# A hybrid decoder block on eight cores: new order of MLA's opening block, causal mask added by TensorE, two score pairs in every block, and one program instead of three

### What does this kernel compute?

```
h = rmsnorm(x)
cq, ckv, kr, gate_mla, gq, gk, gv, gk_low, gate_gla, merge_a, merge_b = split(h @ w_in)
# MLA: 8 heads, 64 + 32 query and key features, 64 value features
q = rmsnorm(cq) @ w_uq ;  k_nope, v = rmsnorm(ckv) @ w_ukv ;  rope on q's 32 and on kr
sc = (q_nope . k_nope + q_rope . k_rope) * 96 ** -0.5
sc = where(kpos <= qpos, sc, -inf)               # the causal mask
y_a = (softmax(sc) @ v * silu(gate_mla)) @ w_mla_br
# GLA: 4 heads, gated linear attention in chunks, then norm, silu(gate_gla), w_gla_br -> y_b
x = x + (sigmoid(merge_a) * y_a + sigmoid(merge_b) * y_b) @ w_out
x = x + sigmoid(rmsnorm(x) @ w_ple_gate) * rmsnorm(p @ w_ple)
out = rmsnorm(x)
```

### What was edited?

Seven edits, in the words of the code:

1. Block 0 has a unit list of its own, `FIRST`: the four G units come last instead of around S1. Its sine table is made behind S1, and the norms of block 1 (`next_tile`) hang on N units. GpSimd's queue loads wuq, wkr, wkk, wkv and then wMb.
2. SyncE's queue loads the input gain behind the first token tile instead of the fourth.
3. The mask moves to TensorE. `never` holds (tri - 1) * 1e9 in bf16, and in a diagonal step a second product, identity times `never`, adds it to the 128 x 128 corner of each head's scores. VectorE's `mask` and its semaphore are gone; the product with V waits for the exponential itself.
4. `one_set` is gone: every block alternates between two pairs of score banks, and every block but the opening prepares in banks 6 and 7.
5. `SHARE` of N goes from 16 to 9.
6. The three stages' streams are put one after another into one `nc.Block`. What a drain and a meeting of the engines guarded is guarded by `last(...)`: a few waits on the final value of named semaphores. At the program's end only the 42 semaphores of the merge stage are waited for.
7. Two memsets of GLA wait for MLA's last store and stand later, and `sg` lies at another address.

The diff, leading blanks left aside (the streams of all three stages lose one or two levels of indentation):

```diff
-    def drain_pass(eng, name):
-        for n in sorted(signals):
-            v = 0 if known is None else known[1][name].get(n, 0)
-            if v:
-                eng.wait_ge(signals[n].sem, v)
+    def last(eng, *names):
+        for n in names:
+            eng.wait_ge(signals[n].sem, 1 if known is None else known[1][n])
+    def drain(eng, stage):
+        last(eng, *(n for n in sorted(signals) if n.startswith(stage + "_") and signals[n].total))
...
+        never = cst[:, 0:64].bitcast(BF16)
...
+                dve.tensor_scalar(out=never, in0=cst[:, C_TRI:C_TRI + 128], scalar1=-1.0, scalar2=1e9,
+                                  op0=ALU.add, op1=ALU.mult).then_inc(*const_ready.mark("never"))
...
-            TILE_OF = {("L", 0): 0, ("L", 1): 1, ("L", 2): 2, ("K", 0): 3}
+            FIRST = ([("T", t) for t in range(4)] + [("L", c) for c in range(3)] + [("K", 0), ("S", 0), ("K", 1), ("S", 1)] + [("Q", i) for i in range(4)]
+                     + [("R", 0), ("X", 0), ("X", 1)] + [("N", i) for i in range(4)] + [("V", t) for t in range(4)] + [("G", c) for c in range(4)])
+            def next_tile(b, u):
+                return {("N", i): i for i in range(4)}.get(u) if b == 0 else {("L", 0): 0, ("L", 1): 1, ("L", 2): 2, ("K", 0): 3}.get(u)
...
-            SHARE = {"T": 1.0, "L": 5.0, "K": 5.0, "S": 9.0, "G": 5.0, "Q": 9.0, "R": 24.0, "X": 10.0, "N": 16.0, "V": 4.0}
+            SHARE = {"T": 1.0, "L": 5.0, "K": 5.0, "S": 9.0, "G": 5.0, "Q": 9.0, "R": 24.0, "X": 10.0, "N": 9.0, "V": 4.0}
...
-                def one_set(b):
-                    return b % 4 < 1
                 def score_bank(f):
-                    return 0 if one_set(flat[f][0]) else 2 * (f % 2)
+                    return 2 * (f % 2)
...
-                    return (6, 2, 7, 3) if one_set(b - 1) else (6, 7)
+                    return (6, 7)
...
+                def low_read(b):
+                    return q_rot.at(b, 1) if b else gate.at(0)
...
                                 ins = pe.matmul(ps[o][:, c0:512], lhsT=kT[0:96, 2 * i + hh, T * 128:(T + 1) * 128], rhs=qT[b % 2][0:96, 2 * i + hh, c0:512],
-                                                start=True, stop=True)
+                                            start=True, stop=j < 4 * (b % 4))
+                            if j >= 4 * (b % 4):
+                                ins = pe.matmul(ps[o][:, c0:c0 + 128], lhsT=ident[:], rhs=never, start=False, stop=True)
                             ins.then_inc(*score.mark(f))
...
-                            pe.wait_ge(*(masked.at(f) if j >= 4 * (b % 4) else prob.at(f)))
+                        pe.wait_ge(*prob.at(f))
...
-                        for t in range(4):
-                            load(0, t)
+                    load(0, 0)
                         sp.dma_start(out=gin_bc[:], in_=g_in.partition_broadcast(128)).then_inc(*w_at["gin"].mark(0, by=16))
+                    for t in range(1, 4):
+                        load(0, t)
...
-                        pool.dma_start(out=wM[:, :, 640:1152], in_=wi[:, :, 672:1184]).then_inc(*w_at["wMb"].mark(0, by=16))
-                        pool.dma_start(out=wkr[:], in_=kchunks(w_kr)).then_inc(*w_at["wkr"].mark(0, by=16))
                         pool.dma_start(out=wuq[:], in_=kchunks(w_uq)).then_inc(*w_at["wuq"].mark(0, by=16))
+                    pool.dma_start(out=wkr[:], in_=kchunks(w_kr)).then_inc(*w_at["wkr"].mark(0, by=16))
                         pool.dma_start(out=wkk[:], in_=kchunks(w_ukvk)).then_inc(*w_at["wkk"].mark(0, by=16))
                         pool.dma_start(out=wkv[:], in_=kchunks(w_ukvv)).then_inc(*w_at["wkv"].mark(0, by=16))
+                    pool.dma_start(out=wM[:, :, 640:1152], in_=wi[:, :, 672:1184]).then_inc(*w_at["wMb"].mark(0, by=16))
...
-                        def mask(f):
-                            b, i, j = flat[f]
-                            if j >= 4 * (b % 4):
-                                c0 = col0(b, j)
-                                dve.wait_ge(*prob.at(f))
-                                dve.tensor_tensor(out=pT[f % 3][:, :, c0:c0 + 128], in0=pT[f % 3][:, :, c0:c0 + 128], in1=tri[:, 0:2, :],
-                                                  op=ALU.mult).then_inc(*masked.mark(f))
...
+        PREPARED = ("M_pv", "M_h_out", "M_g_out", "M_k_rope", "M_q_rope", "M_proj_cp")
+        STORED = ("M_u_out0", "M_u_out1", "M_u_out2")
+        G_WEIGHTS = ("G_in_wP", "G_in_wml", "G_in_wgl_", "G_in_wo", "G_in_wpl", "G_in_wpg")
...
+                    last(pe, "M_prob", "M_h0_in", "M_g0_in", "M_in_wG0", "M_in_wG1", "M_in_wG2")
+                            if n == 0:
+                                last(pe, "M_den_ln", "M_o_cp")
+                    last(sp, *PREPARED)
+                    last(pool, *PREPARED, *STORED)
+                    last(act, *PREPARED, *STORED)
+                    last(dve, *PREPARED, *STORED)
...
+                    last(pe, "G_ub_done", "G_hu0_in", *G_WEIGHTS)
+                    last(sp, "G_ub_done", "G_u_out0", "G_u_out1")
+                    last(pool, "G_ub_done", "G_u_out0", "G_u_out1")
+                    last(act, "G_ub_done", "G_u_out0", "G_u_out1")
+                    last(dve, "G_ub_done", "G_u_out0", "G_u_out1")
...
+        with nc.Block() as block:
+            @block.tensor
+            def _(pe):
+                for stage in (mla, gla, out_):
+                    stage[0](pe)
```

2092 lines of the change are left out of this document (1045 added, 1047 removed).

### What does the profiler show before the change?

The page is one execution under the profiler, slowest core; times in us unless marked ns, Lnnn a source line. Parts: engine busy times, 40 slices in busy tenths (PEclk is TensorE's granted clock), DMA queues, the critical chain, the costliest instruction groups (busy, mean ns, idle before and its releaser), DMA issues. The chain is left out here.

```text
span 1688.1 us, 26710 instructions; the slowest of 8 cores (1667.7 to 1688.1 us)
## 1 busy us (share of the span) xinstructions
PE 1422.0 (84%) x6984; PEld 641.6 (38%) x6984; DVE 882.6 (52%) x1297; ACT 830.0 (49%) x1186; POOL 425.4 (25%) x569
## 2 busy tenths in 40 slices
PE   3577787888777878869999984999999999999983
PEld 1133333333333333324444432444444444444431
DVE  4757665644776643124555552255555555555553
ACT  3154666778546578934444531243344334433432
POOL 2103231302232212211111111233333333333331
PEclk9677999999888999978889985999999999999996
DMA  9532121110220106059341102312232313231121
GB/s 202 98 83 54 57 54 54 54 54 20 85 55 13 41 10 108 20 98 180 86 118 39 39 26 73 118 45 81 86 103 69 115 54 103 71 113 54 54 55 64
DMA packets 44286, 122.69 MB, mean 73 GB/s; under 512 B 7263, under 2 KB 19824, under 8 KB 41072
## 3 DMA queue, kind: packets, MB, share of 16 engines
q1 hardware_dynamic: 27360, 96.89, 19.4%
q0 software_dynamic: 16784, 24.10, 8.9%
HBM read 102.98 MB, written 33.69 MB: 81 GB/s over the span
## 5 line engine op out<-in xcount | busy, mean ns | idle before, releaser
L593 ACT ACTIVATE pT<-ps 128x1024 bf16<-128x1024 f32 (+1 forms) x320 | 277.9, 892 | 160.8 <-PE ps L381 125.3
L397 PE MATMUL ps<-pT,V 128*128 128x512 bf16 (+3 forms) x640 | 186.6, 368 | 55.0 <-ACT dn L582 21.1
L381 PE MATMUL ps<-qT,kT 96*128 96x512 bf16 (+3 forms) x640 | 181.8, 366 | 41.0 <-ACT pT L593 30.7
L293 PE MATMUL ps<-hT,wreg 128*128 128x512 bf16 (+1 forms) x640 | 167.2, 401 | 21.5 <-DVE hT L645 12.4
L828 PE MATMUL ps<-hTG,wreg 128*128 128x512 bf16 x512 | 134.7, 415 | 1.2 <-DVE qt L1030 1.2
L1398 ACT ACTIVATE sa<-ps 128x512 bf16<-128x512 f32 x128 | 75.9, 593 | 121.0 <-PE ps L1217 71.4
L1217 PE MATMUL ps<-hu,wP 128*128 128x512 bf16 x512 | 122.6, 383 | 10.8 <-PEq L791 10.8
L1268 PE MATMUL ps<-wpg,x1nT 128*128 128x512 bf16 x512 | 119.1, 387 | 9.2 <-ACT x1nT L1418 9.2
L1470 DVE TENSOR_TENSOR t<-ps,sa 128x512 bf16<-128x512 f32 x128 | 85.5, 685 | 72.7 <-PE ps L1222 54.6
L1217 PE MATMUL ps<-wreg,wP 128*128 128x512 bf16 x512 | 121.0, 379 | 0.0
L381 PEld LDWEIGHTS ps<-qT,kT 96*128 96x128 bf16 x640 | 64.4, 101 | 136.6 <-issue 97.7
(11 more groups left out here) (171 smaller groups left out, 2467.5 us busy)
## 6 DMA issues: line engine op xcount, KB each, us to landing
xtP<-x SPq DMA_DIRECT2D x32, 512.0 KB, 4.9
out<-xtP SPq DMA_DIRECT2D x32, 512.0 KB, 3.0
xt<-x SPq DMA_DIRECT2D x16, 512.0 KB, 3.8
hTG<-x SPq DMA_DIRECT2D x16, 512.0 KB, 5.0
hu<-hT SPq DMA_DIRECT2D x8, 1024.0 KB, 4.9
hTG<-hu SPq DMA_DIRECT2D x8, 1024.0 KB, 9.6
hu<-hu SPq DMA_DIRECT2D x4, 2048.0 KB, 12.4
wreg<-hu SPq DMA_DIRECT2D x4, 2048.0 KB, 12.8
```

Of the source, the lines that this page charges most:

```text
L293: ins = pe.matmul(ps[o][0:width, :], lhsT=w[:, k, col:col + width], rhs=hT[:, k, :], start=k == 0, stop=k == 7)
L381: ins = pe.matmul(ps[o][:, c0:512], lhsT=kT[0:96, 2 * i + hh, T * 128:(T + 1) * 128], rhs=qT[b % 2][0:96, 2 * i + hh, c0:512], start=True, ...
L397: ins = pe.matmul(ps[4 + hh][:, c0:512], lhsT=V[:, T, i, hh:hh + 2, :].rearrange("p a d -> p (a d)"), rhs=pT[f % 3][:, hh, c0:512], start= ...
L593: act.activation(out=pT[f % 3][:, :, c0:512], in_=big[:, score_bank(f):score_bank(f) + 2, c0:512], func=AF.Exp, scale=SCALE).then_inc(*pro ...
```

### How long did it take before?

| | us |
|---|---|
| median of three runs (1674.55 to 1807.38) | 1675.42 |
| profiled execution | 1689.62 |
| its span on the slowest core, core 2 | 1688.1 |
| busy in that span: TensorE / VectorE / ScalarE / GpSimd | 1422.0 / 882.6 / 830.0 / 425.4 |
| MLA stage, first score to last product with V | 86.7 to 721.3 |
| GLA stage, first to last product | 733.9 to 1032.9 |
| merge stage, from its first product | 1043.6 |
| mean granted TensorE clock of core 2 | 0.917 |

### Faster or slower?

The edit saved 3.3% of the run time.

| | us |
|---|---|
| changed kernel, median of four runs (1619.68 to 1744.87) | 1620.07 |
| kernel before, beside it (1674.36 to 1807.38) | 1674.99 |
| ratio, 95% interval | 0.9673 (0.9651 to 0.9695) |
| span of the profiled execution, core 4, the slowest | 1618.5 |

Faster by 3.3%, 54.9 us where the forecast had 52.7. All ratios here leave out the executions in which one die, at a lower granted clock, took over 1% longer than the other or the whole took over 1.5% more than the fastest of its kernel; the medians contain them.

The account below looks back on a forecast made before the run. Merge is bound by TensorE and untouched; four uncovered holes and mask waits in attention can shrink. Terms -10.4 - 13.7 - 9.6 - 5 + 4 - 12 - 6 = -52.7 from 1675.4 give 1622 us, range 1600 to 1643.

Parts of the forecast that it names:

- Opening: Start until the first score: with G behind Q, rotary products start at 54.9, first score at 76.3; -10.4 us.
- MLA to GLA: Gap between MLA's last product and GLA's first: TensorE waits only for signals already set, V1 ends earlier; -13.7 us.
- GLA to merge: Gap after GLA's last gate product: TensorE may start the merge at 1034.0 instead of 1043.62; -9.6 us.
- End: After the last norm: each engine drains 42 semaphores instead of 142, a last store remains; -5 us.
- The mask's price: Attention blocks: 256 added mask products on TensorE at 0.061 us each, 15.6 us in all, 2.0 per block.
- Its yield in blocks 2, 3, 6 and 7: Attention blocks 2, 3, 6 and 7: as long as before or a little longer; +4 us in the sum.
- The share of N: Attention blocks: the smaller share only moves rotary units later, one step in 16-step blocks, step 19 to 22 in 32-step ones.
- 16-step blocks: Blocks 0 and 4: mask relief and second score pair shorten them until query loads are late; -6 us each, -12.
- 32-step blocks: Blocks 1 and 5: same relief of VectorE over twice the steps, rotary units later; -3 us each, -6.
- the first rival: Attention blocks give more because VectorE's waits behind the masks sat on the path; 1604 us, chance 0.20.
- the third: GLA runs throttled on both dies, the gap before it being gone; 16 us, 1638 us, chance 0.10.
- the fifth: Merge stage: the die stays at clock 0.81 throughout; +135 us, 1757 us, chance 0.02.

Follow-up runs that it names:

- e5_three_blocks: Changed kernel with its three stages in three blocks again, without the reading of semaphores ahead of each meeting; median 1628.52 us, ratio 0.9735 to the kernel before.
- e1_gain_fourth: Changed kernel with the input gain loaded behind the fourth token tile again and an extra GpSimd drain between GLA and merge; ratio 0.9598 to the kernel before.

### Why was the prediction right, and where it was not?

The total was off by 2 us, and that is in part luck: the opening and the end gave 3.4 and 5.2 less than forecast, the attention blocks and the way from GLA through the merge 9.6 and 2.5 more.

- *Opening, -10.4 forecast, -7.0 measured.* The chain was right: Q follows S1 without a wait for weights, and in the run with the gain in fourth place the rotary products start at 53.6 and the first score comes at 75.2, for 54.9 and 76.3. The step that failed is "the earlier load of the input gain gives nothing, because the load of the first weights runs beside it". I looked at what waits for the gain, not at what its arrival sets off. That cost 3.9 us.
- *MLA to GLA, -13.7.* -12.2 in the gap, -1.3 within GLA: right in the sum.
- *GLA to merge, -9.6.* -8.9 in the gap, and 3.2 us more up to the last norm that I had not counted; on core 4 some 1.2 of them arise in the merge's first 34 us, which begin at a granted clock of 0.50 in both kernels. They are not the meeting's, as said at the table.
- *End, -5.* Nothing. That "each engine drains 142 semaphores" was a cost, and the right one: with GpSimd's DRAIN as long as before, 2.66 us, the tail is 6.71 instead of 9.85, and without that DRAIN 4.79, all that was forecast. The step that failed is a cost left out: without the meetings GpSimd's last DRAIN has the DMAs of the whole program behind it. It starts earlier but takes 6.02 us instead of 2.66, and these 3.4 us eat the 3.1.
- *The mask's price, 2.0 us per block.* About right: the doubled products cost 1.2 and 2.3 in blocks 2 and 3. *Its yield in blocks 2, 3, 6 and 7, +1 each:* mis-sized with the wrong sign. The mask alone gave -1.9, -0.7 and -1.9 in 2, 3 and 6; so what went with the masks on the path was worth more than the products. Block 7 was +1.1 by the mask and +3.7 in the whole change, the rest by its clock.
- *The share of N.* I gave it no yield at all, only a later place of the rotary units. Alone it was worth 7.5 us.
- *16-step blocks, -6 each.* -3.3 and -2.4, to 64.4 and 65.5 where 60 to 64 were forecast. *32-step blocks, -3 each.* -6.0 and -4.9. The sum, -18, was close to -16.6, but the shares were the wrong way round, which is luck as well. That the query loads are late next came true in all four: with loads by head pair each of these blocks is 2.7 to 4.3 shorter. Of the 5 us of TensorE's waits that the second pair of score banks was to take off, the blocks kept none.
- *Rivals.* Attention gave 9.6 us more than forecast, half of the way to the first rival. Of the third and the fifth nothing was seen: GLA took 280.5 to 280.6 on all eight cores, and 1100 to 1500 is at 1.00.

### What carries over to other kernels?

An operand that arrives early is not free: follow what its consumer releases, and when those transfers start. When many small loads feed several independent consumers, give each consumer a semaphore of its own; it took 12 us off here, for a few waits more. And before a gain is put down to one part of a change, look at the numbers that were changed beside it: a budget constant gave 7.5 us here that the forecast had at nothing. Last, count what GpSimd's last drain has behind it, or leave it out where all its DMAs are known to have landed.

### What the hardware did that I had not expected

GpSimd's DRAIN took 0.53 us behind 6 DMAs of its own, 2.66 behind 32, 3.40 behind 41 and 6.02 behind 79, 0.08 us each. It isn't a law: in other places it took 4.02 for 41, 4.97 for 47 and 1.60 for 6. It may matter how soon after the last issue it comes and what loads it has behind it; no run shows that. The other engines' drains took 0.02 or less behind a reading of semaphores, and up to 1.40 (VectorE) without one, in e5_three_blocks.

TensorE's granted clock was 0.89 over 15 us in which it only had waits of under 2 us at the ends of the pairs, and stayed at 1.00 when these were filled; the kernel before had such waits and 1.00. And 0.81 on one die turned up in different places of different executions: GLA in the kernel before, block 2 on two cores of e1_gain_fourth, block 6 on die 0 with the masks doubled; in no profiled run across the denser merge stage.
